# Reordering the front and the first routing of a hybrid-mixer and expert kernel: shorter dummy runs, another queue for a small table, interleaved transposes, half-width first scores, an earlier second expert

### What does this kernel compute?

```python
x = layer_norm(x, ln_in_g, ln_in_b)                       # (512, 1024) float32
h = x @ w_in                                              # columns of four token mixers
mix = concat([pool, chunk_attention, window_attention, spatial_gating]) @ w_out
x = layer_norm(ALPHA * x + mix, ln1_g, ln1_b)

# product-key experts: 8 heads, 2 x 128 keys, 16 experts of 16384 for each token and head
q = (x @ w_q).reshape(n_tok, 8, 2, 128)
sc = einsum('thzd,hznd->thzn', q, sub_keys)
top_v, top_i = top_k(sc, 16)
cand_s = top_v[:, :, 0, :, None] + top_v[:, :, 1, None, :]
cand_i = top_i[:, :, 0, :, None] * 128 + top_i[:, :, 1, None, :]
best_s, pos = top_k(cand_s, 16)                           # over the 256 sums
gate = softmax(best_s)
hidden = einsum('pd,pkd->pk', x, expert_u[idx])
y = einsum('pk,pkd->pd', gate * gelu(hidden), expert_v[idx])
out = layer_norm(ALPHA * x + y, ln2_g, ln2_b)
```

### What does the change do?

- The first dummy matmuls stay at 13; the 8 that waited for x are gone; of 5 dummies behind the last but one diagonal one stays.
- The early table (18 KB) is loaded from ScalarE's queue, behind its first table load, not third in SyncE's queue.
- The transposes of tile tb+1 stand inside V's product of tile tb, ahead of its last two chunks.
- The job rotation has 5 banks, the late output projection has bank 5 for itself, and its last two pieces (`out_chunk(..., 7)`, `out_alpha`) stand behind the first key scores.
- The second set of keys (0.5 MB) goes to the place of `v_b` and is loaded once the attention's product with V is through, not after the late output projection.
- Unit 0's queries are copied, transposed and scored in two halves, on different banks; the second half of the scores lies in a bank of y, so the start of y waits until the scores are read.
- The second expert of unit 0 is the better of two sums, first plus second and second plus first key, found ahead of the table of 64 sums; its gather has a wait of its own.

```diff
-BANKS = 6
+BANKS = 5
+LATE_OUT_BANK, Y_BANK = 5, 6
...
-WARM_IN_STATS = 8
-WARM_LAST_WAIT = 5
+WARM_LAST_WAIT = 1
...
-                   for of in (kT[...], x_place[:, 0:PH * NKEYS])]
+                   for of in (kT[...], v_b[...])]
...
@@ SyncE
-            load(early[:, :], early_in, early_loaded)
...
-            produced(sp, ("out", 1))
+            produced(sp, ("PVB",))
             load(keys_sb[1], keys[1], keys_loaded[1])
+            sp.wait_ge(late_out_done, 1)
             load(spread_ln2, rows_ln2_in, rows_ln2_loaded)
...
@@ TensorE
                 for c in range(DC):
+                    if c == DC - 2 and next_tile is not None:
+                        transposed_x(next_tile)
                     x_chunk_ready(tb, c)
...
             warm(WARM_MATMULS)
-            pe.wait_ge(x_loaded[0], 16)
-            warm(WARM_IN_STATS)
             pe.wait_ge(ident_set, 1)
+            transposed_x(0)
             for tb in range(TB - 1):
-                transposed_x(tb)
-                by_token(("V", tb), "VB", tb, GROUP)
+                by_token(("V", tb), "VB", tb, GROUP, tb + 1 if tb + 1 < TB - 1 else None)
...
+            def first_queries_transposed():
+                ps = open_job(("qT", 0))
+                pe.wait_ge(first_q_evac, 1)
+                nc.tensor.transpose(ps[:, 0:P], q_tok[:, 0, 0:P], ident).then_inc(first_qT_done, 1)
+                evacuated(pe, ("q", 0))
+                close(("qT", 0), nc.tensor.transpose(second_qT_ps, q_tok[:, 0, P:2 * P], ident))
+
+            def first_key_scores():
+                ps = open_job(("sc", 0))
+                pe.wait_ge(keys_loaded[0], 16)
+                pe.wait_ge(first_qT_evac, 1)
+                for h in range(QUARTERS):
+                    last = nc.tensor.matmul(ps[rows(h), 0:NKEYS], q_sb[:, 0, 0, rows(h)], keys_sb[0][:, h * 2, :],
+                                            start=True, stop=True)
+                last.then_inc(first_scores_done, 1)
+                evacuated(pe, ("qT", 0))
+                for h in range(QUARTERS):
+                    last = nc.tensor.matmul(second_scores_ps[rows(h), :], q_sb[:, 0, 1, rows(h)],
+                                            keys_sb[0][:, h * 2 + 1, :], start=True, stop=True)
+                close(("sc", 0), last)
...
             queries(0)
+            first_queries_transposed()
+            first_key_scores()
             out_chunk(late_out_ps, 1, 7)
-            transposed_queries(0)
-            close(("out", 1), out_alpha(late_out_ps, 1, end=True))
-            key_scores(0)
+            out_alpha(late_out_ps, 1, end=True).then_inc(late_out_done, 1)
             whole_rows(0)
+            evacuated(pe, ("sc", 0))
             start_y(0)
...
@@ ScalarE
             nc.scalar.activation(std[:, LN_2, 0:1], eps[:, :], ACT.Sqrt)
+            act.dma_start(early[:, :], early_in).then_inc(early_loaded, 16)
...
-            queries(0)
-            transposed_queries(0)
+            produced(act, ("q", 0))
+            nc.scalar.activation(q_tok[:, 0, 0:P], bank(("q", 0))[:, 0:P], ACT.Copy).then_inc(first_q_evac, 1)
+            evac(("q", 0), q_tok[:, 0, P:2 * P], bank(("q", 0))[:, P:2 * P])
+            evac(("qT", 0), q_sb[:, 0, 1, :], second_qT_ps)
...
@@ VectorE
+            dve.wait_ge(first_qT_done, 1)
+            nc.vector.tensor_copy(q_sb[:, 0, 0, :], bank(("qT", 0))[:, 0:P]).then_inc(first_qT_evac, 1)
...
+            def second_expert():
+                a, b = top_v[:, 0, 0, :], top_v[:, 0, 1, :]
+                a_at, b_at = top_i[:, 0, 0, :], top_i[:, 0, 1, :]
+                sum_10, at_01, at_10, first_wins, apart = (second[:, i:i + 1] for i in range(5))
+                nc.vector.tensor_tensor(sum_10, a[:, 1:2], b[:, 0:1], ALU.add)
+                nc.vector.scalar_tensor_tensor(out=at_01, in0=a_at[:, 0:1], scalar=float(NKEYS), in1=b_at[:, 1:2],
+                                               op0=ALU.mult, op1=ALU.add)
+                link(nc.vector.scalar_tensor_tensor(out=at_10, in0=a_at[:, 1:2], scalar=float(NKEYS), in1=b_at[:, 0:1],
+                                                    op0=ALU.mult, op1=ALU.add))
+                nc.vector.scalar_tensor_tensor(out=first_wins, in0=b[:, 1:2], scalar=a[:, 0:1], in1=sum_10,
+                                               op0=ALU.add, op1=ALU.is_ge)
+                link(nc.vector.tensor_tensor(apart, at_01, at_10, ALU.subtract))
+                expert_is_known(nc.vector.scalar_tensor_tensor(out=expert[:, 1:2], in0=apart, scalar=first_wins,
+                                                               in1=at_10, op0=ALU.mult, op1=ALU.add))
...
+                if hp == 0:
+                    dve.wait_ge(first_scores_done, 1)
+                    link(nc.vector.max(top_v[:, 0, 0, low], scores[0]))
+                    nc.vector.max_index(top_i[:, 0, 0, low], top_v[:, 0, 0, low], scores[0])
+                    produced(dve, ("sc", 0))
+                    link(nc.vector.max(top_v[:, 0, 1, low], scores[1]))
+                    link(nc.vector.max_index(top_i[:, 0, 1, low], top_v[:, 0, 1, low], scores[1]))
...
+                    second_expert()
...
-                experts_at(hp, slice(1 if hp == 0 else 0, HALF_K), HALF_K)
+                experts_at(hp, slice(2 if hp == 0 else 0, HALF_K), HALF_K)
...
@@ GpSimd
-                if s == 0:
-                    pool.wait_ge(expert_ready, 1)
-                elif s == 1:
-                    pool.wait_ge(expert_ready, 2)
+                if s <= 2:
+                    pool.wait_ge(expert_ready, s + 1)
                 elif s % HALF_K == 0:
-                    pool.wait_ge(expert_ready, s // HALF_K + 2)
+                    pool.wait_ge(expert_ready, s // HALF_K + 3)
```

More of the change, by code:

```diff
@@ L98, in xT @@
         jobs.append((("xT", tb, 1), "dve_x"))
+    xT(0)
     for tb in range(TB - 1):
-        xT(tb)
+        if tb + 1 < TB - 1:
+            xT(tb + 1)
         jobs.append((("V", tb), "act"))
@@ L108, in psum_jobs @@
                  (("out", 0), "dve"), (("x1T", 0, 0), "act"), (("x1T", 0, 1), "dve"),
-                 (("q", 0), "act"), (("qT", 0), "act"), (("out", 1), "dve_late"), (("sc", 0), "dve"),
+                 (("q", 0), "act"), (("qT", 0), "act"), (("sc", 0), "dve"),
                  *[(("x1", 0, r), "act") for r in range(QUARTERS)], (("x1T", 1, 0), "act"), (("x1T", 1, 1), "act"),
@@ L114, in psum_jobs @@
                  (("q", 3), "act"), (("qT", 3), "act"), (("sc", 3), "dve"),
-                 (("y", 0), None), (("y", 1), None)])
+                 (("y", 0), None)])
     return jobs
@@ L228, in layer_program @@
         kT = sb("kT", [P, 2, T])
+        v_b = sb("v_b", [P, TB, GROUP])
         keys_sb = [of.rearrange("p (m n) -> p m n", m=PH)
-                   for of in (kT[:, :, :].rearrange("p j n -> p (j n)"), x_place[:, 0:PH * NKEYS])]
-        v_b = sb("v_b", [P, TB, GROUP])
+                   for of in (kT[:, :, :].rearrange("p j n -> p (j n)"), v_b[:, :, :].rearrange("p b n -> p (b n)"))]
         qu_tok = sb("qu_tok", [P, 3 * P])
@@ L258, in layer_program @@
         active = sb("active", [P, STEPS])
+        second = sb("second", [P, 5])
         diag = sb("diag", [P, DIAGS, TOKENS])
@@ L280, in layer_program @@
         y_bank = JOB_AT[("y", 0)] % BANKS
[L281 to L286, removed]
+        assert y_bank + 1 == LATE_OUT_BANK
+        y_of = (psum[:, Y_BANK:Y_BANK + 2, 256:256 + HALF_WIDE], psum[:, y_bank:y_bank + 2, 0:HALF_WIDE])
+        late_out_ps = psum[:, LATE_OUT_BANK, 0:WIDE]
+        late_pieces_ps = psum[:, LATE_OUT_BANK, WIDE:WIDE + 6 * QUARTERS]
+        pieces_ps = psum[:, Y_BANK + 1, 0:12 * QUARTERS]
+        warm_ps = psum[:, Y_BANK, 0:P]
+        second_qT_ps = psum[:, Y_BANK, 0:P]
+        second_scores_ps = psum[:, Y_BANK + 1, 0:NKEYS]
         x_left_loaded = sem("x_left_loaded")
@@ L306, in layer_program @@
         dve_evac = sem("dve_evac")
-        dve_late_evac = sem("dve_late_evac")
+        late_out_done = sem("late_out_done")
+        first_q_evac = sem("first_q_evac")
+        first_qT_done = sem("first_qT_done")
+        first_qT_evac = sem("first_qT_evac")
+        first_scores_done = sem("first_scores_done")
         act_x_chunk = sem("act_x_chunk")
@@ L345, in layer_program @@
         stored = sem("stored")
-        evac_sem = {"act": act_evac, "dve": dve_evac, "dve_late": dve_late_evac, "act_x": act_x_chunk, "dve_x": dve_x_chunk}
+        evac_sem = {"act": act_evac, "dve": dve_evac, "act_x": act_x_chunk, "dve_x": dve_x_chunk}
         def bank(name):
@@ L456, in x_chunk_ready, with by_token @@
                 pe.wait_ge((act_x_chunk, dve_x_chunk)[c // X_CHUNKS], X_CHUNKS * tb + c % X_CHUNKS + 1)
-            def by_token(name, weights, tb, width):
+            def by_token(name, weights, tb, width, next_tile=None):
                 ps = open_job(name)
@@ L481, in warm @@
                 for _ in range(n):
```

(47 more changed lines are left out.)

### Where does the old version spend its time?

How to read it: one execution, slowest core, us unless ns; L and a number is a source line. 1 busy time by engine, 2 the same in 40 slices (tenths; PEclk the granted TensorE clock), 3 DMA queues, 4 the chain that set the end, 5 groups by cost and what they waited for, 6 DMA issues and landing times.

```text
span 294.9 us, 4892 instructions; the slowest of 8 cores (293.5 to 295.8 us)
## 1 busy us (share of the span) xinstructions
PE 173.5 (59%) x1981; PEld 111.7 (38%) x1981; DVE 172.4 (58%) x479; ACT 59.1 (20%) x159; POOL 92.1 (31%) x92
## 2 busy tenths in 40 slices
PE   8999999999802595556243736434313542345683
PEld 8786548684401343224121414212101321123472
DVE  3780101833297647976655887766598855555453
ACT  2341102740330321611000221141112100000020
POOL 3000301300067315134445106624412854428000
PEclk9999999999975569955655575865555555555757
DMA  6999999999789999999999999999999999999960
GB/s 156 333 347 327 323 374 313 341 338 334 241 261 293 319 331 344 339 332 337 344 334 341 339 337 343 313 346 334 332 330 343 340 330 344 332 346 340 317 229 18
DMA packets 12893, 93.04 MB, mean 315 GB/s; under 512 B 1604, under 2 KB 1860, under 8 KB 3784
## 3 DMA queue, kind: packets, MB, share of 16 engines
q0 software_dynamic: 9520, 67.11, 67.5%
q1 hardware_dynamic: 3272, 25.56, 26.3%
q10 hardware_dynamic: 80, 0.07, 0.1%
HBM read 92.47 MB, written 0.26 MB: 314 GB/s over the span
## 4 chain that ended last, share of the span: by engine, by line
DMA 39%; PE 27%; DVE 17%; issue 8%; POOL 5%; ACT 2%; SPq 1%; ACTq 0%; DVEq 0%; POOLq 0%
DMA w_place<-in_experts,expert 36%; PE psum L469 6%; PE psum L476 6%; POOL w_place L1301 5%; DVE o_place L1176 5%; PE psum L712 3%; DMA w_place<-in_w_in 3%; PE psum L613 3%; PE psum L523 2%; DVE diag L1186 1%; ACT active L879 1%; PE psum L766 1%; PE psum L673 1%; DVE top_i L1127 1%; DVE o_place L1106 1%
## 5 line engine op out<-in xcount | busy, mean ns | idle before, releaser
L712 PE MATMUL psum<-w_place,diag 128*32 128x128 f32 x1024 | 63.7, 395 | 112.8 <-DVE diag L1186 99.4
L1301 POOL DMA_INDIRECT w_place<-in_experts,expert x67 | 83.2, 1241 | 135.3 <-PE psum L712 98.5
L712 PEld LDWEIGHTS psum<-w_place,diag 128*32 128x32 f32 x1024 | 36.0, 150 | 139.0 <-DVE diag L1186 122.0
L1176 DVE SCALAR_TENSOR_TENSOR o_place<-w_place,o_place 128x1024 f32<-128x1024 f32 x32 | 39.2, 1224 | 24.8 <-DMA w_place<-in_experts,expert 24.8
L1176 DVE SCALAR_TENSOR_TENSOR o_place<-w_place,x 128x1024 f32<-128x1024 f32 x32 | 39.2, 1224 | 15.3 <-DMA w_place<-in_experts,expert 15.1
L879 ACT ACTIVATE active<-hidden 128x1 f32<-128x1 f32 x64 | 13.0, 203 | 140.5 <-DVE o_place L1176 140.4
L1186 DVE TENSOR_SCALAR diag<-same_token,active,gate 128x32 f32<-128x32 f32 x64 | 25.7, 402 | 20.5 <-ACT active L879 20.4
L469 PE MATMUL psum<-w_place,x_place 128*128 128x256 f32 (+1 forms) x80 | 20.2, 406 | 0.8 <-ACT x_place L805 0.7
L476 PE MATMUL psum<-x_place,w_place 128*128 128x128 f32 (+2 forms) x80 | 18.0, 382 | 0.0
L469 PEld LDWEIGHTS psum<-w_place,x_place 128*128 128x128 f32 x80 | 14.8, 190 | 5.5 <-issue 1.5
L476 PEld LDWEIGHTS psum<-x_place,w_place 128*128 128x128 f32 x80 | 11.4, 191 | 5.9 <-issue 3.9
(11 more groups left out here) (174 smaller groups left out, 190.8 us busy)
## 6 DMA issues: line engine op xcount, KB each, us to landing
q_place<-in_wq SPq DMA_DIRECT2D x4, 2048.0 KB, 18.7
o_place<-in_w_out SPq DMA_DIRECT2D x1, 4096.0 KB, 42.8
w_place<-in_w_in SPq DMA_DIRECT2D x1, 3072.0 KB, 21.4
w_place<-in_w_in SPq DMA_DIRECT2D x2, 1536.0 KB, 29.6
q_place<-in_x_rolled SPq DMA_DIRECT2D x3, 512.0 KB, 9.6
w_place<-in_experts,expert POOLq DMA_INDIRECT x67, 19.7
w_place<-in_w_in SPq DMA_DIRECT2D x2, 512.0 KB, 7.3
w_place<-in_w_in SPq DMA_DIRECT2D x1, 1024.0 KB, 11.8
```

The lines of the kernel that those rows point to most:

```text
L712: last = nc.tensor.matmul(y_of[2 * s // STEPS][rows(r), i, :], diag[:, s % DIAGS, :], ring[:, s % RING, at:at + HALF_WIDE], start=False, s ...
L1176: nc.vector.scalar_tensor_tensor(out=products[:, s % 2, :], in0=ring[:, s % RING, 0:D], scalar=1.0, in1=x1_of[2 * s // STEPS], op0=ALU.mul ...
L1301: return nc.gpsimd.indirect_dma_start(out=out, out_offset=None, in_=experts, element_offset=first, in_offset=bass.IndirectOffsetOnAxis(ap= ...
```

### How long did it take before?

| what | value |
|---|---|
| time, median of 3 runs | 299.46 us (298.04 to 300.98) |
| the profiled execution's own time | 297.89 us |
| span of its slowest core (cores: 293.5 to 295.8 us) | 295.8 us |
| busy on that core (page): PE, DVE, ACT, POOL | 59%, 58%, 20%, 31% |
| moved by DMA | 93.04 MB, 67.11 MB of it by the gathers |
| chain of waits: DMA of the experts, share of the span | 42.9% |
| DMA rate from 165 to 285 us | 334 GB/s at a busy share of 0.99 |
| second half of tile 0 normalized | 7.06 us |
| products of V, tiles 0, 1, 2 begin on PE | 9.93, 15.04, 19.80 us, 3.69 us each |
| first unit: last query product, key scores begin, first expert known | 77.6, 79.18, 81.24 us |
| second to eighth expert known | 84.02 us |

### Did it help?

The edit saved 1.4% of the run time.

The kernel after takes 295.11 us (median; 294.49 to 295.31) beside 298.90 us for the kernel before: ratio 0.9861, 95% interval 0.983 to 0.9893, so 3.8 us or 1.4% faster. Measured again later, in the set of runs in which the last experiments stand, it took 294.84 us beside 297.82 us: ratio 0.990, interval 0.9873 to 0.9927. The two intervals overlap; a gain between 3 and 4 us is what can be said.

What follows compares the result with a forecast made beforehand. The kernel was taken as bound by its DMA, 93 MB at 334 GB/s. The hole's 2.7 us plus the end's 1.3 us made 4.0 us, from 299.5 to 295.4 us, between 293.0 and 298.3.

Steps and rivals of the forecast that it cites:

- the hole: DMA load after the static loads, ahead of the gathers: about 3.9 us idle, of which 2.7 us should go.
- Bound by DMA, gain only in the hole and behind the end: Whole kernel: 93 MB at 334 GB/s; only filling the hole before the gathers or shortening what follows the last bytes gains.
- The end, 1.3 us: Last two steps: 16 dummy instructions at half clock outlast the last diagonal; eight fewer end the steps about 1.3 us earlier.
- The front, 1.8 us from the freed TensorE with weights landed ahead: Start to queries: transposes start about 1.7 us earlier without the dummies, and about 1.8 us reaches the queries.
- Scores by halves, 0.6 us: Unit 0's key scores ahead of the first gather: scoring in halves gives some 0.6 us.
- Second keys ahead of the hole: Before the gathers: the second keys, 0.5 MB or 1.6 us at full rate, pass ahead of the hole.
- second expert: Start of the gathers: second gather issued near 80.4 us instead of 84.28; experts three to eight lose about 1 us.
- The rival, a clock at half in the first products: First V products: without dummies the clock halves, the front slips over 3 us, about 301 us; slower given 0.05.

Runs made afterwards that it cites:

- the last experiments: The kernel before with both counts of dummies changed: 296.19 us, ratio 0.9938; and the kernel after as it is, measured again: 294.84 us, ratio 0.990.
- two variants of its own set: The kernel after with the second keys loaded only after the late output projection: 295.38 us; and the kernel after without the early second expert: 295.25 us.

### Why was the prediction right in its sum, and where it missed?

The forecast was 295.4 us from 299.5: 2.7 us from a smaller hole in the DMA load ahead of the first expert gathers, and 1.3 us behind the last bytes (299.46 less 4.0 is 295.5, a slip of 0.1 us). Measured were 295.1 us beside 298.9, and 294.8 beside 297.8 in a second set. The 4.0 us of the forecast stand against 3.8 and 3.0 us: of its two terms the one at the end came as said, and the one of the hole was too large, 2.7 us for 1 to 2 us measured.

**What made the kernel faster.** Two things, of about the same size. First, the gathers start earlier, and DMA, which is busy at a share of 0.99 from then on, keeps the whole lead: the first gather is issued at 79.23 us for 81.21 (medians of the cores), the bytes moved are 0.68 MB ahead at 86 us and 0.64 MB ahead at 280 us, which is 2 us at the 334 GB/s of that stretch. Beside another trace of the old front, that of the kernel with only the dummies of the end cut, the lead at 280 us is 0.33 MB or 1 us, so 1 to 2 us is what two traces can tell. Second, 4 fewer dummies in front of the last two steps: this one edit, made alone in the kernel before, gave 296.4 us beside 297.8 us (ratio 0.9952, interval 0.9932 to 0.9973), 1.4 us. Both together make 2.4 to 3.4 us, for 3.0 and 3.8 us measured.

**Bound by DMA, gain only in the hole and behind the end: right.** From 77 to 81 us the DMA share rose from 0.20 to 0.88 on the slowest core, and from 81 to 84 us it fell from 0.77 to 0.49: the idle share of the 7 us went from 3.9 to 2.0 us, so 1.9 us of it went, where the forecast had 2.7 us. From 90 to 120 us the share is 0.98 or more on every core of both kernels, and no lead was lost in 200 us of gathers.

**The end, 1.3 us: right, with another limit behind it.** The dummies ran at half clock for 3.8 us on the slowest core, past the last diagonal. With fewer of them the last products wait for the v rows of the last gathers (0.37 us on the slowest core of the kernel with that edit alone). A further cut there would meet DMA.

**The front, 1.8 us from the freed TensorE with weights landed ahead: this step failed.** The forecast read the end of the dummies (8.8 us) and the norm (7.06 us) on one core and took the difference for the gain. That core is one of the two on which the transposes start latest, at 8.62 us; in the median it is 8.11 us. With the change the transposes of tile 0 begin 0.9 us earlier in the median (at 7.18 us), the first product of V 0.8 us, the first of K 0.7 us. Two reasons show. The first half of tile 0 of x lands later, and its statistics start at 4.07 us for 3.58. That is no chance of one trace: it lands at 3.98 to 4.34 us in all five traces of kernels that load the early table from ScalarE's queue, and at 3.56 to 3.74 us in the three that load it from SyncE's (medians of cores). And the weights had not landed ahead. In the kernel before, six of eight cores already wait 0.39 to 1.34 us for the second half of V's weights, ahead of the fifth chunk of the first product; the core that the forecast read is one of the two that do not. In the kernel after all eight wait there, 0.44 to 1.57 us (1.31 us on the slowest core, which also waits 0.35 us at the start of the product). The fifth chunk, and with it the rest of the front, moves by 0.5 us (12.19 to 11.68 us), as far as its weights land earlier.

**What stood in its place.** The queries still come 1.6 us earlier. The part that the output projection does not have is due to something that the forecast did not price although its row was in the chain of waits: a pause of 0 to 1.4 us on TensorE (median 0.9), put down to "issue", two records ahead of the small matmul that exchanges the first norm's statistics between partitions, in a stretch that starts with the output projection. In the kernel after it is gone from there on all eight cores, and so it is in four more traces of kernels without the 8 first dummies: the stretch lasts 4.94 us on each of these 40 cores. With the 8 dummies put back it returned (median 0.7 us), the first gather came 1.1 us later, and the kernel took 296.1 us for 294.8 (in two sets of runs with the same 297.8 us for the kernel before; beside two variants of its own set, without the dummies, it was 0.7 to 0.9 us slower). How much of that time is the pause's is not shown: the one execution that was traced with the dummies back took 295.1 us, and its DMA was level with the kernel after from 150 us on. With only the dummies taken out of the kernel before, it moved by exactly the 16 records of the 8 dummies, into a stretch where it cost less (at most 0.2 us on seven cores, 0.7 us on one). A 16 KB packet of the instruction queue starts 2.2 to 2.6 us before TensorE resumes, on the nine cores of these two kernels where the split was read, and 2.3 to 2.6 us on six more with the same front and only the dummies of the end cut. So the pause is very probably a fetch of the next block of instructions that is not done in time, beside a DMA load at a share near 1; that the load makes it late was not tried. "Runtime: NRT & Kernel Launch" of the Trainium skill, section "Instruction fetch mechanics", has the sequencer fetching blocks of 16 KiB by its own DMA queue while it executes, at a cost that is mostly hidden. The trace agrees on the packet (16 KB) and, if the pause is this fetch, differs on the cost: up to 1.4 us here, on the way to the first gather.

**Scores by halves, 0.6 us: nearly.** From the first query product to the first gather it is 7.18 us for 7.56 (medians), 0.4 us. With 0.7 us at the output projection and 0.9 us of the pause that makes the 2.0 us by which the first gather moved. The forecast had 2.4 us: 1.8 and 0.6. It put the first two gathers at 79.1 and 80.4 us; they are at 79.2 and 80.7. That the first gather came so close is luck: two misses, a front overrated and a pause not seen, cancelled.

**Second keys ahead of the hole, second expert: worth little.** Loading the second keys late again cost 0.5 us (295.4 us, ratio 0.9914, interval 0.989 to 0.9937, for 0.990), which the intervals do not separate from zero: 0.5 MB pass as well around the first gathers, where DMA is not full either. Without the early second expert the kernel took 295.2 us (ratio 0.9895): the second gather came 1.1 us later, and the bytes at 86 us were the same: from 81 to 84 us DMA was as busy as with it (a share of 0.89 for 0.85). The forecast's 2.7 us of hole counted both; the lead measured is 1 to 2 us.

**The rival, a clock at half in the first products: did not come.** The clock row of the page shows full speed in every slice up to 81 us, and the matmuls of V (with those of the next mixers' product on the same line) have a mean of 406 ns in both kernels.

**What stays open.** How the 0.7 us of the first part divide over the table's other queue, the interleaved transposes and the dummies, as neither of the first two was run alone. The traces say this much: the second half of V's weights lands at 11.5 to 11.8 us in the five traces with the table on ScalarE's queue, whether the kernel has the 8 first dummies or not, and at 11.9 to 12.1 us in the three others (medians of cores). So the table's move, by which SyncE issues these loads 0.5 us earlier, seems to carry most of it, and the dummies alone give 0.1 to 0.2 us at K in the old front (23.34 us for 23.48 and 23.55). In the new front they are worth 0.3 to 0.5 us there (23.35 us with them, 22.84 and 23.03 us without), and two traces of one kernel differ by up to 0.2 us. Open are also what the edit at the end is worth in the kernel after, where it was not taken back alone, and the gain itself, 3.8 us in one set and 3.0 in the other.

### What carries over to other kernels?

Where DMA is the bound, count the bytes moved up to fixed times on all cores in both traces, and in a second trace of one of the kernels, to see how much of the difference is chance: an earlier start is worth what the count leads by once the queue is full, whatever the engines in front of it gained. Dummies in front of real work last longest on a core whose clock is low (3.8 us at half for 2.3 us at full speed here), and the slowest core of the trace before was one of these, so look at their length on every core. And when an engine starts earlier, look up what the next thing it needs is waiting for, on more than one core, before the whole shift is put into a sum.

### What did the runs show of the hardware?

TensorE can stand still in straight code with no wait that the profile shows, at a fixed place in its instruction stream: a stretch of 4.94 us took up to 1.4 us longer, the place moved by 16 records when 16 records were taken out ahead of it, and a 16 KB packet of the instruction queue started 2.2 to 2.6 us before TensorE went on. Removing or adding a few instructions early in a kernel can so move later work by more than the time for which they hold it up themselves: the 8 dummies delayed the transposes by 0.8 us and the first product of K by 0.5 us, but the first gather by 1.1 us.

A small load is not free of order: with the 18 KB table issued from ScalarE's queue instead of third in SyncE's, the first half of the first tile landed 0.2 to 0.8 us later and the second half of the first weights 0.1 to 0.6 us earlier (medians of cores, five traces against three). That the table's queue is the cause is not shown by a run of its own.
